# A later page gather, an earlier projection tile and a copy on another engine in a two-layer decoder step

## What was changed

Three things are done. In the first layer the matmul that adds up the sum of squares is put behind three of the eight tiles of the second projection product, and the other five follow it. The copy of the gate columns into `pack` goes from VectorE to ScalarE, in both layers. The second group's gathers are tied to later events: quarter 0 to the end of the first group's contexts, quarters 1 to 3 to the evacuations of `gc` 6, `gc` 7 and `gb` 0, and the context gathers to `gb` 1, 2, 3 and `wc` 4.

```diff
@@ TensorE
                 project("pq", 0, raw, needs=each("norm_raw", 0))
-                pe.wait_ge(const_in, 16)
-                total("n1", 7)
-                project("pq", 1, raw)
+                if l == 0:
+                    b = open_bank("pq", 1)
+                    weights(b[:, 0:TT], raw, 3, stop=False)
+                    pe.wait_ge(const_in, 16)
+                    total("n1", 7)
+                    weights(b[:, 0:TT], raw[:, 3:8, :], 5, start=False).then_inc(out_ready, 1)
+                    in_order("pq", 1)
+                else:
+                    total("n1", 7)
+                    project("pq", 1, raw)
@@ ScalarE
                 act.wait_ge(layer_open, l + 1)
+                unit_ = l * UNITS + ROWS_AT
+                slot_ = unit_ % SLOTS
+                act.wait_ge(w_landed[slot_], landed[unit_])
+                copy(pack.rearrange("p k (q c) -> p k q c", q=4),
+                     ring[:, 1024 * slot_:1024 * slot_ + 1024].rearrange("p (k q c) -> p k q c", k=KT, q=4)[:, :, :, 0:8]).then_inc(*up("packed"))
                 act.wait_ge(*out(l, "n1"))
@@ VectorE
                 V.memset(ci[:, :, 24:27], 0.0)
-                unit_ = l * UNITS + ROWS_AT
-                slot_ = unit_ % SLOTS
-                dve.wait_ge(w_landed[slot_], landed[unit_])
-                V.tensor_copy(pack.rearrange("p k (q c) -> p k q c", q=4),
-                              ring[:, 1024 * slot_:1024 * slot_ + 1024].rearrange("p (k q c) -> p k q c", k=KT, q=4)[:, :, :, 0:8]).then_inc(*up("packed"))
                 normalise("n1")
@@ GpSimd
-                pool.wait_ge(*out(l, "ss", 3))
+                pool.wait_ge(*out(l, "cx", 0))
                 plain()
                 gather_quarter(1, 0)
-                pool.wait_ge(*evac(l, "gc", 2))
-                plain()
-                gather_quarter(1, 1)
-                pool.wait_ge(*out(l, "cx", 0))
-                plain()
-                gather_quarter(1, 2)
+                for i, e in ((1, ("gc", 6)), (2, ("gc", 7)), (3, ("gb", 0))):
+                    pool.wait_ge(*evac(l, *e))
+                    plain()
+                    gather_quarter(1, i)
                 for n in range(4, NB):
-                    pool.wait_ge(*evac(l, "gc", n))
+                    pool.wait_ge(*evac(l, "gb", n - 3) if n < 7 else evac(l, "wc", 4))
                     plain()
-                    if n == 4:
-                        gather_quarter(1, 3)
                     gather(n)
```

## What the kernel has to compute

```python
h = rmsnorm(x, norm1_g)                    # sum of squares over D_MODEL = 1024
z = h @ w_in                               # all branches and the merge gates g_a, g_b, g_c
# branch B, sample tokens: attention over 2048 paged latent rows and one new row
q_lat = einsum('bqhd,chd->bqhc', q_nope, w_uk)
s = concat([q_lat . lat_past + q_rope . kr_past, s_new]) * MLA_SCALE
p = softmax(s)
ctx = einsum('bhqk,bkc->bqhc', p[..., :past], lat_past) + ...
# merge
merged = g_a * (o_a @ w_branch_a) + g_b * (o_b @ w_branch_b) + g_c * (o_c @ w_branch_c)
```

## Baseline

| what | before |
|---|---|
| time, median of 3 runs | 1237.23 us (1236.94 to 1239.09) |
| the profiled execution | 1235.3 us, span 1233.3 us |
| TensorE matmul, busy share of the span | 99% |
| VectorE, ScalarE, GpSimd, busy share | 47%, 20%, 14% |
| chain that ended last, share of TensorE | 95% |
| HBM, mean over the span | 170 GB/s |

### Profiler output for the unedited kernel

The page is one execution under the profiler, slowest core; times in us unless marked ns, Lnnn a source line. Parts: engine busy times, 40 slices in busy tenths (PEclk is TensorE's granted clock), DMA queues, the critical chain, the costliest instruction groups (busy, mean ns, idle before and its releaser), DMA issues.

```text
span 1233.3 us, 18630 instructions
## 1 busy us (share of the span) xinstructions
PE 1217.5 (99%) x7414; PEld 1005.6 (82%) x7414; DVE 578.5 (47%) x1449; ACT 247.1 (20%) x656; POOL 172.2 (14%) x242
## 2 busy tenths in 40 slices
PE   7999999999999999999999999999999999999997
PEld 6877877878788888888888787787878888888886
DVE  7866557733345332421179747466423453333212
ACT  3432325310100111110023324252202011111000
POOL 2012435021000000020001124431300000000000
PEclk9999999999999999999999999999999999999998
DMA  9423477378244444464454334774864444444440
GB/s 348 152 95 120 112 267 302 127 259 321 96 149 153 141 150 153 140 229 149 141 159 142 103 103 147 249 299 162 322 226 126 140 151 147 143 154 145 153 137 35
DMA packets 62485, 211.11 MB, mean 171 GB/s; under 512 B 8144, under 2 KB 9200, under 8 KB 57536
## 3 DMA queue, kind: packets, MB, share of 16 engines
q1 hardware_dynamic: 50832, 151.95, 38.3%
q0 software_dynamic: 11072, 57.62, 12.8%
q10 hardware_dynamic: 496, 0.36, 0.1%
HBM read 200.64 MB, written 9.25 MB: 170 GB/s over the span
## 4 chain that ended last, share of the span: by engine, by line
PE 95%; DVE 3%; issue 1%; ACT 0%; DMA 0%; SPq 0%; DVEq 0%; ACTq 0%
PE banks L549 79%; PE banks L1017 1%; PE banks L1047 1%; PE banks L939 1%; PE banks L693 1%; DVE arena L1620 1%; PE banks L964 1%; PE banks L651 0%; PE banks L980 0%; DMA arena<-in_x 0%; PE banks L849 0%; PE banks L1023 0%; PE banks L566 0%; PE banks L950 0%; PE banks L824 0%
## 5 line engine op out<-in xcount | busy, mean ns | idle before, releaser
L549 PE MATMUL banks<-arena 128*128 128x264 f32 x4512 | 1031.1, 388 | 5.3 <-DVE arena L1514 5.2
L549 PEld LDWEIGHTS banks<-arena 128*128 128x128 f32 x4512 | 851.5, 190 | 168.5 <-issue 11.6
L1141 ACT ACTIVATE arena<-banks 128x256 f32<-128x256 f32 (+8 forms) x232 | 81.3, 375 | 396.2 <-PE banks L549 292.8
L2113 DVE TENSOR_SCALAR arena<-arena 128x256 f32<-128x256 f32 x44 | 18.2, 414 | 129.9 <-ACT arena L1141 129.7
L2149 DVE SCALAR_TENSOR_TENSOR arena<-banks,arena 128x264 f32<-128x264 f32 x16 | 6.9, 433 | 133.4 <-PE banks L549 133.4
L2357 POOL COPY arena<-arena 128x2 f32<-128x2 f32 x44 | 13.8, 314 | 383.8 <-ACT arena L1141 275.8
L1961 DVE STREAM_TRANSPOSE arena<-arena 128x512 f32<-128x512 f32 x64 | 40.4, 680 | 0.0
L1172 ACT ACTIVATE arena<-banks 128x264 f32<-128x264 f32 x32 | 12.5, 391 | 139.1 <-PE banks L549 139.1
L1434 ACT ACTIVATE arena<-arena 128x256 f32<-128x256 f32 x44 | 18.4, 417 | 66.4 <-DVE arena L2115 66.4
L1709 DVE SCALAR_TENSOR_TENSOR arena<-arena,banks 128x264 f32<-128x264 f32 x16 | 6.9, 429 | 51.7 <-PE banks L549 51.7
L2120 DVE SCALAR_TENSOR_TENSOR arena<-arena 128x256 f32<-128x256 f32 x44 | 18.7, 426 | 26.2 <-ACT arena L1434 26.2
(11 more groups left out here) (441 smaller groups left out, 1061.0 us busy)
## 6 DMA issues: line engine op xcount, KB each, us to landing
arena<-in_weights SPq DMA_DIRECT2D x229, 512.0 KB, 3.5
arena<-in_weights SPq DMA_DIRECT2D x113, 256.0 KB, 3.7
arena<-in_s POOLq DMA_DIRECT2D x2, 2048.0 KB, 10.6
out_ss_o<-arena POOLq DMA_DIRECT2D x16, 256.0 KB, 3.0
arena<-in_mla_w POOLq DMA_DIRECT2D x4, 1024.0 KB, 7.8
arena<-in_c POOLq DMA_DIRECT2D x4, 512.0 KB, 6.2
out_sc_o<-arena POOLq DMA_DIRECT2D x16, 128.0 KB, 4.2
arena<-in_x SPq DMA_DIRECT2D x3, 264.0 KB, 4.9
```

What stands on the lines that cost most here:

```text
L549: mm = nc.tensor.matmul(dst, ring[:, at_:at_ + 128], rhs[:, j, :], start=(start and j == 0), stop=(stop and j == k - 1))
L1141: return A(dst, src, ACT.Copy, scale=scale)
L2113: link(ts(cv, fc[:, j % 3, 0:TP], w[0], par[:, Q_FB + j:Q_FB + j + 1], ALU.mult, ALU.add))
```

## Timing with the edit

The kernel now needs 2.2% more time.

The changed kernel took 1262.92 us (median of 4, 1260.59 to 1263.86) against 1237.09 us of the kernel before (median of 4): a ratio of 1.0222, 95% interval 1.0205 to 1.0238, slower. Its profiled span is 1260.3 us against 1233.3, 27.0 us longer.

The account below looks back on a forecast made before the run. TensorE, busy 99% of the span, bounds the kernel. About 14 us of waits and 2 us of lower clock a layer make 32 us in two layers; 1237 + 32 - 4.5 gives about 1265 us, range 1254 to 1275.

Parts of the forecast that it names:

- The first wait: TensorE, both `wc` banks full, waits from about 290 us for VectorE's first `wc` evacuation at about 298: 8 us.
- The second wait: TensorE waits again, 5 to 7 us, for the second `wc` evacuation, behind quarter 3's gather and its 1.3 us transpose.
- the 5.4 us of work: Work TensorE was said to have after the first `wc` evacuation, while quarter 3 lands: 5.4 us.
- the 7 to 9 us assumed: Quarter 3's gather, held until `gb` 0: issue at about 300 us, landing at 307 to 309.
- landing times: Second group's page gathers: 7.7 to 11.8 us to land, so quarter 1 at about 292 us, quarter 2 at 295.
- The lower clock: TensorE after the waits in each layer: 2 us lost to a lower clock.
- The gains: First layer's contexts: idle 2.46 us and eight slow matmuls may vanish, 4 us; with the start's 0.5, 4.5 us.
- the start: Kernel start: three tiles ahead of the sum and the copy on ScalarE let a weight load begin at most 0.5 us earlier.
- The way in which the kernel might have been faster: Gathers after the contexts land within 3 us, transposes finish before banks are needed: 1233 us; chance of faster 0.03.

## Looking back

### Why the prediction was right, and where its sizes were off

The prediction was 1265 us, in a range of 1254 to 1275; the kernel took 1262.92, and the direction and the range held. The main cause of the measured outcome is the one it named: VectorE transposes the second group's quarters ahead of taking the `wc` gate products out of their banks, the change lets those quarters land only after TensorE needs the banks, and TensorE waits, 9.01 and 1.79 us in the first layer, 8.70 and 3.96 in the second. With VectorE's order alone altered, so that the late quarters come behind the `wc` evacuations, the kernel took 1230.16 us, 4.1 us less than the kernel before on the same chip where the changed one took 25.8 us more on its own, and no such wait was left. With the gathers put back to their old events alone it took 1234.32 us, the time of the kernel before (ratio 0.9994, 0.9984 to 1.0005).

Point by point:

- The first wait, forecast as 8 us, was 9.01 and 8.70 us. The chain of events was as told: gate copy, gather, two sets of transposes, evacuation. In the first layer quarter 1 was being transposed 8.1 us after its issue, quarter 2 9.7 us.
- The second wait was mis-sized: 5 to 7 us were forecast, 1.79 and 3.96 us measured. The step that failed was the 5.4 us of work that TensorE was given between the two waits. That is its full-speed time; the same 24 matmuls took 8.12 and 7.31 us, as they began at a granted clock of 0.50 and 0.57 after the first wait. The slow work ran inside a stretch whose end was set by the third quarter's gather, so it took from the wait what it added itself. That gather was also faster than the 7 to 9 us assumed: its transposes began 6.5 us after the issue in the first layer and 7.9 in the second. The forecast took its landing times from the context gathers (7.7 to 11.8 us); the quarters' own rows of the kernel before show 6.0 to 8.8 us for the latents and 5.4 to 9.0 for the keys, and were the rows to read.
- The lower clock was put at 2 us a layer, a size for which the prediction had no row. Set against 0.224 us per matmul, the runs behind the waits took 2.9 us longer in the first layer and 5.0 in the second. The loss in both layers together was 31.6 us, against 32 forecast. The two errors, 6.2 us too much for the second waits and 3.9 too little for the clock, are in good part one and the same, as 4.7 us of the slow work lay between the waits and took the place of waiting. With that set aside, the first waits were 1.7 us longer than forecast, the second stretches 1.6 shorter and the extra time at the lower clock behind them 0.8 shorter; that these nearly cancel is luck.
- The gains were put at 4.5 us, and 4.76 were there: 0.45 by the time of the first contexts, 4.31 in the contexts, where the idle gap went and the eight matmuls behind it ran at a granted clock of 1.00, not 0.57. In the kernel with the gathers back the gap came again, at the same matmul; so in the first layer the gathers in flight during the contexts bring it about. The prediction gave no reason for it; the last section sets the gap against a late block of TensorE's instructions.
- That the start is worth at most 0.5 us held in the trace, but with the gathers back the start and the copy on ScalarE together could not be told from zero. VectorE's normalised input ends the wait there in both kernels, and its first product begins at 16.56 us in both: taking the copy off VectorE did not bring it forward, as ScalarE now copies first and begins the root of the sum at 14.32 us instead of 13.91, and VectorE waits 0.60 us for that. What moved is the small gate product on TensorE, which begins at 15.59 us instead of 16.43.
- The way in which the kernel might have been faster, gathers that land within 3 us, did not come: none landed in less than 5.3 us. Being faster took another route, an issue early enough for the landing (all four quarters at the end of the contexts, 1231.46 us) or a later use.

### What to carry to other kernels

A transfer that is moved later needs every engine that waits for it looked at, and what stands behind that wait in the engine's program: here an evacuation that had nothing to do with the gather stood behind it, and two banks were all the slack there was. When a trigger is moved, move the consumer's place in its program with it; the same late gathers cost 26 us with the old order of VectorE and gained 4 us with the new one. When summing waits in a row, look at what ends each stretch: here the slow matmuls between the two waits lay in a stretch that a gather ended, so by this account they took the place of waiting, and only the matmuls at the lower clock behind the last wait cost extra (0.2 us in the first layer, 3.1 in the second). Where an engine stops between equal instructions and the profile names no releaser, set the stop against the packets of the DMA queue that carries its instructions.

### What the runs showed beyond that

TensorE stood still for 2.46 us in the kernel before, and for 2.18 us with the gathers back, in the middle of a run of equal matmuls, after the 88th of 128; the profile names no releaser. All 128 ran in one piece in the first layer when no gather of the second group had yet been issued, but also in the second layer of the kernel before, where these gathers were issued as early. So early gathers do not always make the gap. With VectorE's order altered, a gap of 1.20 us without a releaser showed up elsewhere, near the end of the second group's scores. The Trainium skill's "Runtime: NRT & Kernel Launch", in the section on instruction fetch, says that an engine's instructions come by DMA in blocks of 256 and that the cost is mostly hidden. The traces bear out such blocks, and here the cost was not always hidden. In every kernel DMA queue 8, of the kind `instruction`, moved 59 packets of 16 KB, and TensorE left 15,254 records (matmuls, weight loads and waits), 59.6 times 256, so by its size this queue carries TensorE's program. From the DMA view of the kernel before, over the whole span and from 264 to 265 us (packets, MB, share of 16 engines):

```profile
q8 instruction: 59, 0.97, 0.3%
...
q8 instruction: 1, 0.02, 5.8%
```

By the packet times in the traces, this one ran from 264.30 to 265.23 us, inside the gap, and TensorE went on at 266.60. With the gathers back it ran from 263.37 to 264.33, and TensorE went on at 265.67. With VectorE's order altered a packet took 2.9 us, until 308.20, and TensorE went on at 309.49. A shorter stop in the second layer's contexts, with the gathers back, ended in the same way, at 874.62 after a packet that ended at 873.10. All four stops thus ended 1.3 to 1.5 us after a packet, and all four lie at the same place (193 or 194) when TensorE's records are counted in steps of 256. With the second group's gathers in flight, this packet began 1.0 to 2.8 us after the contexts did, in both layers of the kernel before and of the one with the gathers back; in the three kernels with later gathers it began within 0.3 us of their start, in both layers. So the early gathers delay a block of TensorE's instructions. In the second layer of the kernel before it came in time, at 873.19 us, and no stop followed. That the stops are waits for the late block fits every row here, but no run changed the block alone, so it is argued and not shown.
